# A two-stream transformer step on eight cores: phase-by-phase order replaced by shared weights and a list-scheduled order

## The diff under test

The kernel is written anew around the same arithmetic. Both streams pass each layer together: the mixer's weights are loaded once for both, the FFN's w_down is loaded whole into SBUF once per layer, and w_gate and w_up are still loaded for each stream. X no longer stays in SBUF: each tile is loaded from and stored to DRAM at each phase's end. The normalized tile is turned by a DMA transpose instead of TensorE. The modulation is computed in blocks of 512 columns, as four groups of 128 columns with 32 rows of output each; the four blocks that the first phase needs are computed with the condition broadcast over 128 rows. FFN gate/up use four PSUM banks and one SG buffer instead of eight and two. Operations carry a cost and a lane, and before code is generated a list scheduler takes, for each engine, the head of the lane that can start first by the modelled costs. The core of the diff:

```diff
+    def arrange(self):
+        last_w, readers = {}, {}
+        n = len(self.ops)
+        users = [[] for _ in range(n)]
+        left = [0] * n
+        ready = [0.0] * n
+        queues = {}
+        for op in self.ops:
+            deps = self.depends(op, last_w, readers)
+            left[op.gidx] = len(deps)
+            for d in deps:
+                users[d.gidx].append(op)
+            queues.setdefault((op.eng, op.lane), deque()).append(op)
+        byeng = {e: [k for k in queues if k[0] == e] for e in self.ENGS}
+        free = {e: 0.0 for e in self.ENGS}
+        line = 0.0
+        tab = None
+        order = []
+        while len(order) < n:
+            pick = None
+            for e in self.ENGS:
+                heads = []
+                for k in byeng[e]:
+                    q = queues[k]
+                    if q and left[q[0].gidx] == 0:
+                        at = max(free[e], ready[q[0].gidx])
+                        if q[0].tab not in (None, tab):
+                            at += 1.28
+                        heads.append((at, q[0].prio, k))
+                if not heads:
+                    continue
+                first = min(h[0] for h in heads)
+                best = min((h for h in heads if h[0] <= first + 0.12), key=lambda h: h[1])
+                if pick is None or best[0] < pick[0]:
+                    pick = best
+            s, _, k = pick
+            op = queues[k].popleft()
+            e = op.eng
+            tab = op.tab or tab
+            free[e] = s + op.cost
+            if op.dma:
+                begin = max(line, s + op.cost)
+                line = begin + op.nbytes / self.DMA_RATE
+                done = line + self.DMA_LAT
+            else:
+                done = s + op.cost
+            op.t0, op.t1 = s, done
+            for u in users[op.gidx]:
+                g = u.gidx
+                left[g] -= 1
+                if op.dma:
+                    t = done
+                elif u.eng == e:
+                    t = done + (0.0 if e == "pe" else 0.06)
+                else:
+                    t = done + self.LAT[e]
+                if t > ready[g]:
+                    ready[g] = t
+            order.append(op)
+        self.span = max(free.values())
+        self.ops = order
+        self.byeng = {e: [] for e in self.ENGS}
...
+    XR = [alloc("xr%d" % i, [128, D], F32) for i in range(4)]
+    HT = [alloc("ht%d" % s, [128, 8, 1024], BF16) for s in range(2)]
+    QA = cur[0]
     HID = alloc("HID", [128, NFF, 1024], BF16)
-    cur[0] = HID_off + HIDB
-    cur_ring0 = cur[0]
-    RING = [alloc("ring%d" % i, [128, 4096], BF16) for i in range(4)]
-    MOD = [alloc("mod%d" % i, [128, D], F32) for i in range(3)]
-    IDN = alloc("idn", [128, 128], BF16)
+    QB = cur[0]
+    WD = alloc("WD", [128, NFF, 1024], BF16)
+    RING = [alloc("ring%d" % i, [128, 4096], BF16) for i in range(NRING)]
...
-        def tail():
-            b = bank_t
-
-            def tr(e):
-                ins = None
-                for kc in range(8):
-                    ins = e.transpose(out=bankbf(b)[:, kc * 128:(kc + 1) * 128],
-                                      in_=sc["hb"][q][:, kc * 128:(kc + 1) * 128], identity=IDN[:])
-                return ins
-            P.add("pe", tr, reads=sc["hk"][q] + ["idn"], writes=pk(b))
-            P.add("act", lambda e: e.activation(
-                out=HT[:, :, hi * 128:(hi + 1) * 128], in_=bankbf(b).rearrange("p (kc t) -> p kc t", kc=8),
-                func=AF.Copy), reads=pk(b), writes=[("HT", hi)])
-        return tail
...
+    def pre_tile(s, i, x, m0, m1, lane, inplace, tmp_b=None):
+
+        q = hbt()
+        if inplace:
+            tmp, tk = x[:], x.k()
+        else:
+            tmp, tk = bank(tmp_b, 2), pk(tmp_b, 2)
+        dve("tt", x.k() + m0.k(), tk, 1024, lane, out=tmp, in0=x[:], in1=m0[:], op=ALU.mult)
+        dve("stt", tk + m1.k() + [("rs", i)], HB[q].k(), 1024, lane, out=HB[q][:], in0=tmp, scalar=RS[:, i:i + 1],
+            in1=m1[:], op0=ALU.mult, op1=ALU.add)
+        P.add("sp", lambda e: e.dma_start_transpose(out=HT[s][:, :, i * 128:(i + 1) * 128], in_=HB[q][:]),
+              reads=HB[q].k(), writes=HT[s].km(range(8), 1024, i * 128, (i + 1) * 128), dma=True, cost=0.1,
+              nbytes=524288, lane=lane)
...
+    def transition(stage, i, b, last):
+
+        k, l, sub, s = stage
+        lane = "T%d" % k
+        x = XR[xrt()]
+        x_load(s, i, x, k < 2, "X%d" % k)
+        j = ss2t()
+        q = hbt()
+        act(HB[q][:], bank(b, 2), AF.Square, pk(b, 2), HB[q].k() + [("ss2", j)], 1024, acc=SS2[:, j:j + 1], lane=lane)
+        act(RS2[:, j:j + 1], SS2[:, j:j + 1], AF.Sqrt, [("ss2", j), "epsb"], [("rs2", j)], 1, lane=lane,
+            bias=EPSB[:, 0:1], scale=1.0 / D)
+        dve("tt", pk(b, 2) + GATE.k(), pk(b, 2), 1024, lane, out=bank(b, 2), in0=bank(b, 2), in1=GATE[:], op=ALU.mult)
+        dve("recip", [("rs2", j)], [("rs2", j)], 1, lane, out=RS2[:, j:j + 1], in_=RS2[:, j:j + 1])
+        dve("stt", pk(b, 2) + [("rs2", j)] + x.k(), x.k(), 1024, lane, out=x[:], in0=bank(b, 2),
+            scalar=RS2[:, j:j + 1], in1=x[:], op0=ALU.mult, op1=ALU.add)
+        lane = "N%d" % k
+        x_store(s, i, x, last, lane)
+        if not last:
+            x_stat(i, x, lane)
+            act(RS[:, i:i + 1], SS[:, i:i + 1], AF.Sqrt, [("ss", i), "epsb"], [("rs", i)], 1, lane=lane,
+                bias=EPSB[:, 0:1], scale=1.0 / D)
+            dve("recip", [("rs", i)], [("rs", i)], 1, lane, out=RS[:, i:i + 1], in_=RS[:, i:i + 1])
+            pre_tile(s, i, x, MOD[0], MOD[1], lane, True)
...
+                for j in range(4):
+                    ins = e.matmul(PSUM[32 * j:32 * j + 32, b * 512:b * 512 + 128],
+                                   lhsT=SCT32[:, kc].rearrange("p r c -> p (r c)"),
+                                   rhs=wt.ap[:, kc, j * 128:(j + 1) * 128], start=(kc == 0), stop=(kc == 7))
...
+    startw = [Slot(wtile(I["mod_w"][0], D, D + 512), [128, 8, 512]), Slot(wtile(I["mod_w"][0], D + 512, 2 * D), [128, 8, 512]),
+              Slot(wtile(I["mod_w"][0], 0, 512), [128, 8, 512]), Slot(wtile(I["mod_w"][0], 512, D), [128, 8, 512])]
...
-            for gi, (f0, nf) in enumerate(dgroups):
-                wd, kd = ring_load(wd2[f0 * 128:(f0 + nf) * 128, :].rearrange("(c p) n -> p c n", p=128),
-                                   [128, nf, 1024])
-                for ii in range(4):
-                    i = ps * 4 + ii
-
-                    def mm(e, wd=wd, f0=f0, nf=nf, i=i, ii=ii, first=(gi == 0), last=(gi == len(dgroups) - 1)):
-                        ins = None
-                        for c in range(nf):
-                            for hcol in range(2):
-                                ins = e.matmul(bank(2 * ii + hcol), lhsT=HID[:, f0 + c, i * 128:(i + 1) * 128],
-                                               rhs=wd[:, c, hcol * 512:(hcol + 1) * 512],
-                                               start=(first and c == 0), stop=(last and c == nf - 1))
-                        return ins
-                    P.add("pe", mm, reads=[kd] + [("HID", f0 + c) for c in range(nf)], writes=pk(2 * ii, 2))
...
+    def ffn(stage):
+        k, l, sub, s = stage
+        P.lane = "F%d" % k
+        wg2, wu2, wd2 = I["ffn_w_gate"][l], I["ffn_w_up"][l], I["ffn_w_down"][l]
+        groups = [(g * 4, min(4, NFF - g * 4)) for g in range((NFF + 3) // 4)]
+        for gi, (f0, nf) in enumerate(groups):
+            wg = Slot(wtile(wg2, f0 * 128, (f0 + nf) * 128), [128, 8, nf * 128])
+            wu = Slot(wtile(wu2, f0 * 128, (f0 + nf) * 128), [128, 8, nf * 128])
+            if l == 0:
+                for ml, cb in MODS[s][gi]:
+                    mod_block(ml, cb)
             for tt in range(2):
-                proj_fm(KT[:, gg, tt * 512:(tt + 1) * 512], [("kt", gg, tt)], wkv, kkv, sample, gg * 128, tt)
-                drain_mod(1)
-        for gg in range(2):
-            wq, kq = ring_load(wtile(wqkv, gg * 512, (gg + 1) * 512), [128, 8, 512])
-            for hh in range(4):
-                for tt in range(2):
-                    proj_fm(QT[:, hh, tt * 512:(tt + 1) * 512], [("qt", hh, tt)], wq, kq, sample, hh * 128, tt)
-            rope_flush()
-            fin = None
+                for f in range(nf):
+                    bg, bu = one(), one()
+                    proj_feat(s, f * 128, tt, wg, bg)
+                    proj_feat(s, f * 128, tt, wu, bu)
+                    act(SG[:], bank(bg), AF.Silu, pk(bg), ["sg"], 512)
+                    dve("tt", pk(bu) + ["sg"], HID.km([f0 + f], 1024, tt * 512, (tt + 1) * 512), 512,
+                        out=HID[:, f0 + f, tt * 512:(tt + 1) * 512], in0=SG[:], in1=bank(bu), op=ALU.mult)
+            wg.done()
+            wu.done()
+            if s == 0:
+                P.add("pool", lambda e, f0=f0, nf=nf: e.dma_start(
+                    out=WD[:, f0:f0 + nf, :], in_=wd2[f0 * 128:(f0 + nf) * 128, :].rearrange("(c p) n -> p c n", p=128)),
```

(225 more changed lines are left out.)

1061 lines of the change are left out of this document (411 added, 650 removed).

## The program it belongs to

```python
for layer in range(DEPTH):
    mp = modulation(c_ctx[None, :], mod_w[layer], mod_b[layer])   # context: c_ctx
    msm = modulation(c, mod_w[layer], mod_b[layer])               # latent: c
    hp = modulate(rms_norm(xp, norm_pre_mix[layer]), mp[0], mp[1])
    hs = modulate(rms_norm(xs, norm_pre_mix[layer]), msm[0], msm[1])
    if layer % 2 == 0:
        op = mixer_ab(hp, ab_w_in[e], sgu_w[e], sgu_b[e], sgu_g[e], ab_w_out[e])
        osm = mixer_ab(hs, ab_w_in[e], sgu_w[e], sgu_b[e], sgu_g[e], ab_w_out[e])
    else:
        ...  # qkv projection, context_attention and latent_attention, @ attn_w_o
    xp = xp + mp[2] * rms_norm(op, norm_post_mix[layer])
    xs = xs + msm[2] * rms_norm(osm, norm_post_mix[layer])
    hp = modulate(rms_norm(xp, norm_pre_ffn[layer]), mp[3], mp[4])
    hs = modulate(rms_norm(xs, norm_pre_ffn[layer]), msm[3], msm[4])
    fp = swiglu(hp, ffn_w_gate[layer], ffn_w_up[layer], ffn_w_down[layer])
    fs = swiglu(hs, ffn_w_gate[layer], ffn_w_up[layer], ffn_w_down[layer])
    xp = xp + mp[5] * rms_norm(fp, norm_post_ffn[layer])
    xs = xs + msm[5] * rms_norm(fs, norm_post_ffn[layer])
```

## The kernel as it stood

| | before |
|---|---|
| median of 3 runs | 1835.78 us |
| profiled execution, its time | 1836.05 us |
| its span (core 0, the slowest of 8) | 1834.3 us |
| TensorE (PE) busy | 1502.5 us, 82% |
| VectorE (DVE) busy | 607.8 us, 33% |
| ScalarE (ACT) busy | 565.7 us, 31% |
| DMA packets moved | 177.91 MB |
| HBM read | 304.76 MB |
| mean granted TensorE clock, core 0 | 0.934 |
| chain that ended last, by engine | PE 62%, DMA 15%, DVE 10%, issue 7%, ACT 5% |

### Profiler output for the unedited kernel

One profiled execution on the slowest core, in us unless ns is written; L12 is line 12 of the kernel. 1 busy time (PEld: TensorE's weight loads), 2 busy tenths in 40 slices (PEclk: granted clock), 3 DMA queues, 4 the chain that ended last, 5 costly groups with the idle time before them and its releaser, 6 DMA issues.

```text
span 1834.3 us, 21169 instructions; the slowest of 8 cores (1810.2 to 1834.3 us)
## 1 busy us (share of the span) xinstructions
PE 1502.5 (82%) x7309; PEld 699.6 (38%) x7309; DVE 607.8 (33%) x952; ACT 565.7 (31%) x1076; POOL 144.4 (8%) x177
## 2 busy tenths in 40 slices
PE   2457978999695967869999889699998867699997
PEld 1223434444243323334443345344434433344443
DVE  0421373122144535461122436621124313612122
ACT  1231252111024364551112264511122365511111
POOL 1101001111010000000001100000011000000010
PEclk9997988999897999979999989799999899799999
DMA  9997657997883701034439915334399311334396
GB/s 181 157 145 98 157 82 93 123 143 97 157 136 61 131 1 24 1 81 68 70 58 169 199 57 86 81 63 77 58 165 154 94 27 20 58 58 81 58 156 155
DMA packets 159100, 177.91 MB, mean 97 GB/s; under 512 B 6138, under 2 KB 127818, under 8 KB 158992
## 3 DMA queue, kind: packets, MB, share of 16 engines
q0 software_dynamic: 146192, 143.27, 52.8%
q1 hardware_dynamic: 12740, 33.27, 5.8%
q10 hardware_dynamic: 64, 0.01, 0.0%
HBM read 304.76 MB, written 10.58 MB: 172 GB/s over the span
## 4 chain that ended last, share of the span: by engine, by line
PE 62%; DMA 15%; DVE 10%; issue 7%; ACT 5%; DVEq 0%; SPq 0%; POOL 0%; ACTq 0%; POOLq 0%
PE psum L646 28%; PE psum L674 14%; PE psum L614 5%; DMA mrw<-mod_b 4%; DMA mwx<-mod_w 3%; PE psum L700 2%; DMA ring<-ab_w_in 2%; DVE psum L592 2%; PE psum L885 2%; ACT expb L979 2%; DVE tmpHID L562 2%; PE psum L805 2%; PE psum L861 2%; PE psum L988 1%; DMA mrw<-norm_post_ffn 1%
## 5 line engine op out<-in xcount | busy, mean ns | idle before, releaser
L646 PE MATMUL psum<-HT,ring 128*128 128x512 bf16 x2816 | 616.5, 381 | 2.3 <-DVE mrw L430 2.3
L646 PEld LDWEIGHTS psum<-HT,ring 128*128 128x128 bf16 x2816 | 275.6, 98 | 339.0 <-issue 14.3
L674 PE MATMUL psum<-ring,HID 128*128 128x512 bf16 x1408 | 312.3, 384 | 30.9 <-DVE X L596 17.4
L655 ACT ACTIVATE sg<-psum 128x512 f32<-128x512 f32 x176 | 105.1, 597 | 518.1 <-PE psum L646 469.3
L657 DVE TENSOR_TENSOR HID<-sg,psum 128x512 bf16<-128x512 f32 x176 | 119.8, 686 | 414.5 <-PE psum L646 402.7
L674 PEld LDWEIGHTS psum<-ring,HID 128*128 128x128 bf16 x1408 | 138.3, 99 | 204.3 <-issue 44.8
L592 DVE TENSOR_TENSOR psum<-psum,mod 128x1024 f32<-128x1024 f32 x64 | 78.5, 1227 | 268.9 <-ACT junk L587 268.9
L587 ACT ACTIVATE junk<-psum 128x1024 bf16<-128x1024 f32 x64 | 65.2, 1019 | 329.5 <-PE psum L674 280.2
L614 PE MATMUL psum<-ring,OT 128*128 128x512 bf16 x512 | 116.4, 390 | 6.6 <-DVE OT L1014 5.0
L988 PE MATMUL psum<-expb,vt 128*128 128x256 bf16 (+3 forms) x176 | 52.6, 303 | 58.2 <-ACT expb L979 34.8
L579 ACT ACTIVATE HT<-psum 128x1024 bf16<-128x1024 bf16 x64 | 65.0, 1020 | 113.2 <-PE psum L575 112.1
(11 more groups left out here) (112 smaller groups left out, 1188.2 us busy)
## 6 DMA issues: line engine op xcount, KB each, us to landing
ring<-ffn_w_down POOLq DMA_DIRECT2D x40, 1024.0 KB, 13.0
mw<-mod_w POOLq DMA_DIRECT2D x42, 512.0 KB, 10.7
ring<-ffn_w_gate POOLq DMA_DIRECT2D x20, 1024.0 KB, 8.8
ring<-ffn_w_up POOLq DMA_DIRECT2D x20, 1024.0 KB, 12.5
mod<-mscr SPq DMA_DIRECT2D x24, 512.0 KB, 4.8
ring<-ab_w_in POOLq DMA_DIRECT2D x6, 1024.0 KB, 16.7
ring<-attn_w_qkv POOLq DMA_DIRECT2D x6, 1024.0 KB, 10.3
X<-xs SPq DMA_DIRECT2D x8, 512.0 KB, 15.4
```

The source lines that it names most:

```text
L646: ins = e.matmul(bank(b), lhsT=w[:, kc, f * 128:(f + 1) * 128], rhs=HT[:, kc, tt * 512:(tt + 1) * 512], start=(kc == 0), stop=(kc == 7))
L655: P.add("act", lambda e, j=j, b=bg: e.activation(out=SG[j][:], in_=bank(b), func=AF.Silu), reads=pk(bg), writes=sgk)
L674: ins = e.matmul(bank(2 * ii + hcol), lhsT=HID[:, f0 + c, i * 128:(i + 1) * 128], rhs=wd[:, c, hcol * 512:(hcol + 1) * 512], start=(first ...
```

## Timing with the edit

New time over old: 0.9109, so faster.

The kernel after takes 1672.13 us (median of 8 runs, 1668.43 to 1681.65) against 1836.46 us (median of 10). The ratio is 0.9109 with a 95% interval of 0.909 to 0.9129: 164 us faster.

The account below looks back on a forecast made before the run. The prediction took TensorE to bound the kernel, busy 1502.5 of 1834.3 us. It summed 1413 us busy, 55 us at the start and about 100 us for tail, waits and reused buffers to 1568 us, predicting 1570 us, range 1490 to 1680.

Parts of the forecast that it names:

- TensorE's work: 1502 - 59 - 30 = 1413 us: TensorE's busy time over the whole kernel: 1502 us before, less 59 for transposes and 30 more, leaves 1413 us.
- perhaps 20: Modulation on TensorE: computing it in wider blocks saves perhaps 20 us more.
- The projections that it took as unchanged: Matmuls on TensorE, gate/up at 0.219 us each: the change leaves them as they are, so most busy time stays.
- The transposes and the waits before them (59 + 122 us) leave TensorE: At the seams: 59 us of transposes and 122 us of idle time before them go; the other stream fills norm waits.
- Attention gets a second stream to draw on: Attention and mixer stretches, as 1050 to 1200 us with 120.46 us busy, get a second stream; no separate gain stated.
- 55 us until the first projection: At the start: 55 us until the first projection, still waiting for modulation weights and X, but for fewer of them.
- Sharing w_down takes away more than the round trips of X and 64 transposes add, so the DMA should keep up after the start: DMA traffic after the start: sharing w_down outweighs the added transfers; the software queue moved 143.27 MB before.
- About 100 us for the tail, waits and reused buffers: Idle allowance of about 100 us: tail, fixed-order waits that the scheduler's costs miss, and loads of reused buffers.
- The named danger, transposes with 4.6 us exposed each (294 us): At all seams: 64 slow DMA transposes hold up X transfers, adding 294 us, about 1862 us; slower overall: 0.09.

## Afterwards

### Why the prediction was right in direction and range, and 102 us too low

**The main cause.** The gain of 164 us (ratio 0.9109) is 79 us less busy time and 85 us less idle time on TensorE, and it comes from transposing by DMA and from the automatic order of two streams together. Transposing by DMA alone, put into the old kernel, brings 14 us (0.9924); all the rest of the change, with the transposes left on TensorE, brings 56 us (0.9696); both bring 164. The reason is in the waits. In the old kernel with DMA transposes, projections wait 110 us for transposed tiles, and 60 of the longest 92 us pass after the norm, while the transpose is on its way through the DMA; with the other stream's matmuls to run meanwhile, all 64 transposes hold TensorE for 23.0 us. The order counts on every engine. With TensorE's operations kept in the order in which the program adds them, the kernel is at 0.9838 of the time before, 134 us slower than with the list scheduler. With ScalarE's and VectorE's kept so it is at 1.1071 (360 us slower), and with no scheduler at all at 1.1738 (483 us). Without it the new kernel is slower than the old one. Why is in part open: X goes through DRAM and the norm works in place, which makes VectorE wait 170.5 us for stores where it waits 60.5 us in the scheduled kernel, but the unscheduled order was never arranged by hand.

**TensorE's work: 1502 - 59 - 30 = 1413 us. Right within 10 us, with two errors that partly cancel.** It is busy for 1423.1 us. The transposes' 59 us are gone. The modulation's matmuls were busy for 63.1 us before and 33.4 us after, so 30 us less; the text said "perhaps 20" and the sum took 30. The projections that it took as unchanged are busy for 744.7 us instead of 724.2, 20 us more, and other groups for 12 us less.

**The transposes and the waits before them (59 + 122 us) leave TensorE, "and the work of the other stream fills the wait": right.** The two halves belong together, as the 14 us of the transposes alone show; what the text did not have is that the DMA transpose brings a wait of its own, which the other stream fills too.

**Attention gets a second stream to draw on: in part.** The three attention matmuls waited 58.2 + 5.5 = 64 us before and wait 24.7 + 17.3 = 42 us after, and from 1050 to 1200 us TensorE is still idle for 44 us at a clock of 0.82.

**55 us until the first projection: 26 us too early, but only 6 us short in the sum.** It started at 80.74 us. The timeline of the kernel after:

```profile
51.53 5.14 PE L518 MATMUL psum<-ring,sctb 128*128 128x512 bf16 x16 [5.46 <-DMA ring<-mod_w]
58.98 3.61 PE L518 MATMUL psum<-ring,sctb 128*128 128x512 bf16 x16 [2.32 <-DMA ring<-mod_w]
66.84 0.59 PE L893 MATMUL psum<-idn,sgw 128*128 128x128 bf16 x4 [4.25 <-DMA sgw<-sgu_w]
80.74 3.57 PE L518 MATMUL psum<-ring,ht 128*128 128x512 bf16 x8 [13.31 <-DMA ht<-hb]
```

The modulation weights are multiplied until 62.6 us, and the first transposed tile lands 18 us later: the norm had to wait for them, and the transpose was issued at 66.0 us into a DMA whose share in the first 150 us is 1.00. The prediction left out that the transpose now queues with the weights. That is still earlier than in the kernel before, whose first projection (L700) started at 105.3 us. In the sum the 55 us stand beside TensorE's busy time, which already holds the 20.0 us of matmuls up to that point; the idle time until then is 60.75 us, so the two errors nearly cancel, and that is luck. Cutting the later modulation blocks to a quarter left the first projection where it was (80.97 us), so they are not what delays it; whether the bytes of the start itself are was not tried.

**"Sharing w_down takes away more than the round trips of X and 64 transposes add, so the DMA should keep up after the start": wrong.** HBM traffic fell by 30 MB, reads and writes together, but DMA time did not fall. Queue shares times span give the time of all 16 DMA engines: the weight queue (software) went from 969 to 665 us, and the other (hardware), with X and the transposes, from 106 to 411 us. One gives 304 us and the other takes 304, and the span is shorter. TensorE waited 46.5 us for w_gate and w_up, 41.6 of them between 360 and 760 us, in the FFN of layer 0, where the DMA share is 1.03. The prediction took an average over the kernel; but modulation blocks, gate, up and the whole w_down are all asked for in that stage. With a quarter of the later modulation bytes the kernel gained 40 us and these waits fell to 22.2 us.

**"About 100 us for the tail, waits and reused buffers": the mis-sized term.** The forecast of 1570 us was 102 us below the measured 1672. The sum allowed 55 + 100 = 155 us of idle time and 246.7 us came, 92 more; the other 10 us are busy time. Of the 246.7 us, 60.75 are the start, so this term measured 186 us instead of 100. It holds the 46.5 us of waits for gate and up weights that were left out, 25 us between the first projection and 150 us, and 42 us before the attention matmuls. The 100 came from no row, and the result lies 8 us inside the upper end of the range (1490 to 1680 us): that it is inside owes something to luck.

**The named danger, transposes with 4.6 us exposed each (294 us): did not happen.** 64 of them held TensorE for 23.0 us. With a single stream, in the old kernel, it was 110 us.

**Left open.** What sharing w_down, the round trip of X and the PSUM split are worth each, and whether the scheduler would help the old kernel, was not tried.

### What to carry to other kernels

Moving work off the busiest engine is worth little where its consumer waits for the same chain and for the transfer that takes the work's place; look first at what else that engine could do in the wait, and give it that. When an automatic order replaces a hand-made one, undo it for one engine at a time: here the order of TensorE was worth 134 us of a gain of 164, and that of ScalarE and VectorE 360 us, more than the whole of it. Add an estimate of idle time only to busy time that it does not overlap. Check the DMA by stage and not by its average, above all where new prefetches fall into the stage that already reads most.

### What the runs showed of the hardware

A DMA transpose of a 128x1024 bf16 tile (0.26 MB) took about 2.1 us of all 16 DMA engines. In the kernel before, with the transposes moved to the DMA, the hardware queue went from the first of these lines (span 1834.3 us) to the second (span 1822.8 us):

```profile
q1 hardware_dynamic: 12740, 33.27, 5.8%
q1 hardware_dynamic: 80324, 50.06, 13.6%
```

That is 247.9 - 106.4 = 141.5 us for 64 tiles, or 16.79 MB at 119 GB/s. Taking them out of the kernel after gives 24.6% of 1669.8 us less 15.8% of 1773.8 us, 130.5 us, the same within a tenth. This is time among other transfers, and a tile's way is longer than its share: up to 23.1 us from issue to landing in the old kernel with DMA transposes. The Trainium skill, in "DMA: Bandwidth & Descriptors", section "Latency and other measured facts", gives 261 GB/s for a DMA transpose with a non-contiguous middle dimension; here, among other transfers, the rate by queue share was under half of that, and the measurement decides.

Matmuls with 32 output rows each, on four column groups, overlap in part. A block of 32 such matmuls of 128 columns took 0.63 us at the full clock and 1.05 us where the granted clock was 0.50:

```profile
142.82 1.05 PE L626 MATMUL psum<-ring,sct 128*32 128x128 bf16 x32 [8.37 <-DVE hb L531]
160.06 0.63 PE L626 MATMUL psum<-ring,sct 128*32 128x128 bf16 x32
```

One after the other they would take an estimated 32 x 0.219 / 4 = 1.75 us, by the gate/up matmuls before at the full clock, so they ran 2.8 times as fast. The old block of 256 columns took 1.03 us at the full clock in the trace of before, so the time per column is under a third. The Trainium skill, in "TensorE: Matmul & The Clock Gate", section "Part 3: Packing small matmuls — row/col tiling", says that matmuls on distinct parts of the array run at once; the trace agrees in kind.

Interleaving two streams on ScalarE brings table loads:

```profile
L526 ACT ACT_TABLE_LOAD x50 | 64.2, 1283 | 104.6 <-PE psum L518 78.8
```

There are 50 of 1283 ns each, 64.2 us, where the kernel before had 23; with TensorE in program order there were 25. ScalarE was busy for only 32% of the span, and no run shows them to cost time.
